# A rounding remainder taken from PSUM by DVE in place of Pool, and fewer idle products on PE

**Profiler page.** One profiled execution on the slowest core, in us unless ns is written; L12 is line 12 of the kernel. 1 busy time (PEld: TensorE's weight loads), 2 busy tenths in 40 slices (PEclk: granted clock), 3 DMA queues, 4 the chain that ended last, 5 costly groups with the idle time before them and its releaser, 6 DMA issues.

```text
span 1073.1 us, 15435 instructions
## 1 busy us (share of the span) xinstructions
PE 951.2 (89%) x6032; PEld 671.7 (63%) x6032; DVE 487.5 (45%) x1053; ACT 223.9 (21%) x437; POOL 22.6 (2%) x34
## 2 busy tenths in 40 slices
PE   4798999999799988888689899999979998888878
PEld 3657888877755544444375788887866554444437
DVE  2667599798721111111029667989263111111102
ACT  2002132301412211212121212411032222121121
POOL 1000000000100000000000001000020000000000
PEclk9599999999699999999889998999979999999998
DMA  9999332579469999999943942442095999999951
GB/s 283 387 384 350 144 98 79 174 268 395 182 258 416 417 417 418 417 418 416 392 174 131 343 154 85 158 145 91 6 413 214 414 419 417 417 417 416 418 207 40
DMA packets 85808, 305.64 MB, mean 285 GB/s; under 512 B 4240, under 2 KB 6912, under 8 KB 69376
## 3 DMA queue, kind: packets, MB, share of 16 engines
q1 hardware_dynamic: 85344, 304.51, 72.4%
q0 software_dynamic: 416, 0.46, 0.6%
HBM read 303.90 MB, written 1.05 MB: 284 GB/s over the span
## 4 chain that ended last, share of the span: by engine, by line
PE 60%; DMA 23%; DVE 9%; issue 3%; ACT 3%; SPq 2%; DVEq 0%; ACTq 0%
DMA ring<-in_w_up 21%; PE ps L521 15%; PE ps L760 12%; PE ps L775 6%; PE ps L515 5%; PE ps L465 4%; DVE arena L1179 4%; PE ps L674 3%; PE ps L866 3%; PE ps L700 2%; PE ps L456 2%; DMA ring<-in_w_ada 2%; PE ps L568 2%; PE ps L745 1%; PE ps L558 1%
## 5 line engine op out<-in xcount | busy, mean ns | idle before, releaser
L760 PE MATMUL ps<-ring,arena 128*64 128x256 f32 x2048 | 235.2, 382 | 42.2 <-DMA ring<-in_w_up 39.7
L760 PEld LDWEIGHTS ps<-ring,arena 128*64 128x64 f32 x2048 | 145.1, 137 | 116.8 <-issue 55.5
L521 PE MATMUL ps<-hT,ring 128*128 128x256 f32 x768 | 168.1, 380 | 0.0
L521 PEld LDWEIGHTS ps<-hT,ring 128*128 128x128 f32 x768 | 146.4, 191 | 20.7 <-issue 1.0
L465 PEld LDWEIGHTS ps<-const,arena 128*128 128x128 f32 (+1 forms) x580 | 68.2, 151 | 111.2 <-issue 99.7
L465 PE MATMUL ps<-const,arena 128*128 128x128 f32 (+1 forms) x580 | 102.1, 303 | 31.9 <-issue 15.6
L1522 DVE COPY arena<-ps 128x256 f32<-128x256 f32 x64 | 27.2, 425 | 225.3 <-PE ps L760 225.3
L775 PE MATMUL ps<-ring,rstd 128*64 128x512 f32 x512 | 123.9, 605 | 0.0
L1063 ACT COPY arena<-ps 128x512 f32 x64 | 37.7, 589 | 316.8 <-PE ps L465 316.8
L1179 DVE SCALAR_TENSOR_TENSOR arena<-ring,silu_c,arena 128x512 f32<-128x512 f32 x132 | 99.2, 752 | 4.7
L1323 DVE SCALAR_TENSOR_TENSOR arena<-arena,taps 128x256 f32<-128x256 f32 x232 | 92.3, 481 | 0.0
(11 more groups left out here) (179 smaller groups left out, 801.6 us busy)
## 6 DMA issues: line engine op xcount, KB each, us to landing
ring<-in_w_gate SPq DMA_DIRECT2D x64, 1024.0 KB, 20.1
ring<-in_w_up SPq DMA_DIRECT2D x64, 1024.0 KB, 21.9
ring<-in_w_down SPq DMA_DIRECT2D x64, 1024.0 KB, 18.8
ring<-in_w_ada SPq DMA_DIRECT2D x24, 2048.0 KB, 13.9
ring<-in_w_in SPq DMA_DIRECT2D x14, 2048.0 KB, 17.5
ring<-in_w_out SPq DMA_DIRECT2D x4, 2048.0 KB, 7.9
ring<-in_w_attn_out SPq DMA_DIRECT2D x2, 2048.0 KB, 8.2
ring<-in_w_conv_out SPq DMA_DIRECT2D x2, 2048.0 KB, 8.5
```

The costliest lines, as they stand in the source:

```text
L521: last = mm(ps[:, bank + n // 2, (n % 2) * T:(n % 2 + 1) * T], wt[:, c, n * P:(n + 1) * P], hT[:, c, :], start=c == 0, stop=c == DC - 1)
L760: last = mm(ps[g * BLK:(g + 1) * BLK, 0, 0:FE], xe[:, buffer, c, :], gate_up_of(slot)[:, g, c, :], start=c == 0, stop=c == DC - 1)
```

**Timings so far.**

| What | us |
| --- | --- |
| median of 3 runs (lowest, highest) | 1069.88 (1068.22, 1071.38) |
| the profiled execution, its own time | 1074.86 |
| span of its profile | 1073.1 |
| layer 0: choice of experts begins, `member` written | 273.08, 281.27 |
| layer 0: `sorter` written, sorting products begin, end of them | 286.93, 288.25, 296.5 |
| layer 1: choice of experts begins, `member` written | 789.76, 798.00 |
| layer 1: `sorter` written, sorting products begin, end of them | 803.66, 804.35, 812.6 |
| busy: PE, DVE, ACT, Pool | 951.2, 487.5, 223.9, 22.6 |

**Task.**

```python
def hierarchical_moe(h, w_group, b_group, w_router, b_router, w_gate, w_up, w_down):
    t = h.reshape(B * L, D)
    g_logits = t @ w_group + b_group
    g_sel = jnp.argmax(g_logits, axis=-1)            # one of 4 groups
    e_logits = (t @ w_router + b_router).reshape(T, N_GROUPS, EXPERTS_PER_GROUP)
    e_in = jnp.take_along_axis(e_logits, g_sel[:, None, None], axis=1)[:, 0]
    top_v, top_i = lax.top_k(e_in, TOP_K_INNER)      # two of its 8 experts
    combine = ...                                    # p_group * softmax(top_v), scattered over 32 experts
    for e in range(N_EXPERTS):
        hid = jax.nn.silu(t @ w_gate[e]) * (t @ w_up[e])
        y = y + combine[:, e:e + 1] * (hid @ w_down[e])
```

**Patch.** DVE subtracts the rounded tokens from the tokens in PSUM, after it has written `member` and `gap` and before it waits for the ranks. ACT no longer copies the unrounded tokens to SBUF, and Pool no longer subtracts. `keep_warm(14)` becomes `keep_warm(8)`; in the trace one such product is two instructions, so that 28 become 16.

```diff
@@ PE
                     s.rank_done.sem, 1)
-                keep_warm(14)
+                keep_warm(8)
@@ Pool
                 pool.memset(sorted_x[:, :, PAIRS:PADDED], 0.0).then_inc(s.tail_zero.sem, 1)
-                for g in range(4):
-
-                    pool.wait_ge(*s.hn_kept.at(g + 1))
-                    part = slice((g % 2) * 512, (g % 2 + 1) * 512)
-                    pool.tensor_tensor(hn_rest[:, g // 2, part], hn[:, g // 2, part], hn_rounded[:, g // 2, part],
-                                       ALU.subtract).then_inc(s.hn_rest_ready.sem, 1)
@@ ACT
                     part = slice((g % 2) * 512, (g % 2 + 1) * 512)
-                    nc.scalar.copy(hn_rounded[:, g // 2, part], ps[:, g, :])
-                    nc.scalar.copy(hn[:, g // 2, part], ps[:, g, :]).then_inc(s.hn_kept.sem, 1)
+                    nc.scalar.copy(hn_rounded[:, g // 2, part], ps[:, g, :]).then_inc(s.hn_kept.sem, 1)
@@ DVE
                 tt(gap, top_b, top_a, ALU.subtract).then_inc(s.gap_ready.sem, 1)
+                for g in range(4):
+                    dve.wait_ge(*s.hn_kept.at(g + 1))
+                    part = slice((g % 2) * 512, (g % 2 + 1) * 512)
+                    tt(hn_rest[:, g // 2, part], ps[:, g, :], hn_rounded[:, g // 2, part],
+                       ALU.subtract).then_inc(s.hn_rest_ready.sem, 1)
 
                 dve.wait_ge(*s.rank_done.at(1))
```

**Effect.** New time over old: 0.9966, so close to no change.

The changed kernel takes 1065.93 us in the median of 11 runs (1063.75 to 1067.70), the kernel before 1069.34 us in 11 runs beside them (1067.94 to 1071.46). The ratio is 0.9966, with a 95% interval from 0.9954 to 0.9977: 3.4 us less between the medians, 2.5 to 4.9 us by the interval.

A forecast was written before the change was run, and what follows sets the result against it. The chain of waits through DVE's small operations, PE's ranking and sorting was taken to bound the stage. Gross gain 2 x 2.0 + 1.3 + 0.7 = 6.0 us, less 3 us for the clock, written as net 2.7: 1067.2 us, between 1063.5 and 1070.8.

The forecast's parts named there:

- DVE without Pool: In each layer's choice of experts, four 128x64 DVE operations slow beside Pool's subtraction return to 0.23 us, worth 3.3 us.
- Four subtractions on DVE: Between choice and sorter, they take 2.7 us, 1.4 us within DVE's rank wait; sorter ready 2.0 us earlier per layer.
- The overhang of 1.3 and 0.7 us: Before the sorting, 28 idle products outlast the earlier sorter by 1.3 us (layer 0) and 0.7 us (layer 1); 16 don't.
- Half clock: In the sorting, some 3 us per layer at 0.5 instead of 0.25 us a product cost 1.5 us each, 3 us in all.
- the wait of "some 2 us": Before the sorting, PE stands idle for some 2 us with 16 products, so part of the sorting runs at half clock.
- Its slow case: Clock stays at half through almost all the sorting in both layers, losing 4 us in each; kernel ends near 1072 us.

**Why the prediction was right, and where its steps missed.**

The kernel became 3.4 us faster, 1069.34 to 1065.93 us, where 2.7 us and 1067.2 us were forecast. The ratio of 0.9966 lies just beyond the 0.3% within which the prediction put its larger chance, and the interval, 0.9954 to 0.9977, reaches to both sides of that line.

**The main cause is that DVE's choice of experts no longer runs beside Pool's subtraction.** That makes the choice 3.31 and 3.38 us shorter, 6.69 us in two layers. With Pool put to work on unrelated tiles at the same place, the four slow operations came back and the kernel took 1071.28 us, no faster than before. Of the 6.69 us the subtractions on DVE take back 1.82 us, and the sorting products, which now run in part at half clock, 3.54 us; the shorter idle products add 1.78 us. That leaves 3.1 us.

The two halves of the change do not add up. The subtraction on DVE alone, with all 28 idle products, took 1063.62 us; the shorter idle products alone took 1065.95 us, the same median as both halves together. So the times do not show that this change is better than shorter idle products alone; that the freed DVE is its largest term is shown by the profiles and by the two other kernels.

The terms, as the stage shows them:

- *DVE without Pool: 3.3 us less in each layer.* Right. From the choice's begin to the ranking it takes 5.02 and 5.00 us instead of 8.33 and 8.38 us. In every kernel profiled with Pool at work there it took 8.3 to 8.4 us, in both without 5.0 us. Four operations of 128x64 that took 0.93 to 1.2 us now take 0.22 or 0.23 us. Under Pool's work each of them ended about 0.1 us behind one of Pool's operations. The Trainium skill, "SBUF — State Buffer", section "Who interferes with whom", says that a DVE operation with two SBUF inputs contends with a GpSimd operation that reads SBUF, that the ports they share are an exclusive lock which goes by the order of issue, and that reductions on this chip never contend. The trace agrees: the slow ones all have two inputs in SBUF, and the reductions among them took 0.22 us. That it is these ports is the skill's account; the runs show only that Pool's company is the cause.
- *Four subtractions on DVE cost 1.3 us net in each layer.* A little too high: ranking to sorter grew by 0.9 us. Each subtraction was 0.68 us long, as forecast, but four in a row overlap and take 2.48 us, not 2.7 us. The sorter is ready 2.4 us earlier in each layer, not 2.0 us.
- *The overhang of 1.3 and 0.7 us, by which the idle products outlasted the sorter, goes away.* Right in size: 1.20 and 0.58 us. With the idle products cut alone and Pool as before, the profile showed just these.
- *Half clock costs 1.5 us in each layer, for 3 us at which a product takes twice as long.* Near in layer 0 (1.42 us), but in part by luck: half clock held for 3.4 us, and two products took 0.85 us instead of 0.49 us, less than twice as long. Too low in layer 1 (2.12 us), where half clock held for 5.3 us. The step that failed there is the wait of "some 2 us" that PE would stand idle: in layer 1 the clock stood at 1.00 during the idle products, 16 of them took 2.05 us instead of 3.08 us, and PE was without work for 3.8 us. Its sorting was granted 0.75 on average, layer 0's 0.82. That the clock is the whole of this loss is shown by the kernel with the subtraction on DVE and 28 idle products: the sorter was as early, the sorting was granted 1.00 and took 8.2 us instead of 9.6 and 10.3 us.

The sum is 6.65 us of earlier sorting less 3.54 us of slower sorting, or 3.1 us. The prediction had 6.0 us less 3 us, which is 3.0 us and not the 2.7 us that it wrote; its misses offset each other in part. Its slow case, half clock through almost all the sorting and 1072 us, did not come: the clock rose 3.7 us into the sorting in layer 0 and 5.3 us into it in layer 1. Behind layer 1's stage the rest of the kernel took 259.0 us before and 259.5 us after, so what that stage gained stays nearly whole to the end.

Two things stay open. One is the clock's rule. Not the wait of PE alone decides: with the subtraction on DVE and 28 idle products PE waited 2.5 us in layer 1 and the sorting ran at 1.00 throughout; with Pool at work on unrelated tiles it waited 1.6 us in layer 1, and the clock fell 1.6 us into the sorting. The other is how far one profile stands for the median run: the profiled execution of before took 1074.86 us, and the time by which its idle products outlasted the sorter depends on the clock in them. With the idle products cut alone the stages explain 1.8 us, and the medians differ by 3.4 us.

**What to carry to other kernels.**

Work that is off the chain of waits can still lengthen it: look for the same operation on DVE with two durations, and for what Pool does during the longer one. When an engine's chain becomes shorter or its order changes, the idle products beside it have to be sized anew by the profile: too many delay the next real product (by 1.35 us in layer 0 before), too few can leave it at half clock. The gains of two changes that each pay alone need not add up.

**What the hardware showed.**

- Pool's four subtractions of 128x512 stretched four DVE operations of 128x64 with two inputs in SBUF from 0.22 us to 0.93 to 1.2 us, and left the reductions among them at 0.22 us. Pool's four took 4.93 us with the tiles of before and with other tiles; no run shows them without DVE at work beside them.
- A DVE subtraction of 128x512 with one operand in PSUM and a float32r result takes 0.68 us, as long as a multiplication of that size with a float32 result. Four in a row take 2.48 us, as each begins before the last has ended.
- Two sorting products took 0.49 us from start to start at 2.4 GHz and 0.85 us at 1.2 GHz.
- The same 16 idle products took 3.05 to 3.08 us in layer 0 and 2.05 to 3.8 us in layer 1, by the clock that was granted there, so that the same number of products left PE idle for 2.28 us in one layer of the changed kernel and for 3.82 us in the other.
